# Weight pieces stored two to a block of 2 MB, the shares of one piece 128 KB apart instead of 64 KB

## The chip, the cores and the metric

The kernel runs on the 8 cores of one Trainium2 chip, all running the same program; each is given all the weights and its own part of the tokens. The metric is the device time in microseconds of the slowest core. Before the change it is 788.53 us (median of 3 runs, 786.92 to 788.89).

## The reference, cut to what matters

The block takes 256 tokens of width 2048 and mixes them twice: sparse attention beside a Mamba-2 scan, then an expert retrieval (PEER) in which each token gathers 8 x 16 expert rows.

```python
h = rmsnorm(x, attn_norm[l])
proj = h @ w_in[l]                      # q, kv, gates, z, xBC, dt, merge gates
...
merged = g[:, :, 0] * (o_nsa @ w_branch_nsa[l]) + g[:, :, 1] * (o_ssm @ w_branch_ssm[l])
x = x + merged @ w_out[l]
x = x + peer_ffn(rmsnorm(x, ffn_norm[l]), peer_w_q[l], peer_sub_keys[l], peer_u[l], peer_v[l])
```

In `peer_ffn` every token picks experts by a product key and takes `u[eb]` and `v[eb]`, rows of 2048 numbers. All data are float32, so one such row is 8 KB.

## The kernel before, in words

Each core computes 32 of the 256 tokens and reads, whatever it computes, the whole of the weight matrices. On the host these are cut into pieces of 128 x 2048 numbers (1 MB): an array of a kind (`w_q`, `w_x`, `w_wo` and so on) has the shape (number of pieces, 128, 2048), and piece `i` is one contiguous megabyte. One piece, `small`, is 128 x 1280.

The table `STREAM` fixes the order of the 181 pieces: `small`, then "heavy" pieces (`cmpk`, `cmpv`, `slck`, `wink`, `v`, `b`, `x`), which need three passes of TensorE, with "light" pieces (`q`, `z`, `mg0`, `mg1`, `c`, `bn`) put between them, then light ones alone (`bs`, `wo`, `wqa`, `wqb`). Pieces of one kind come in ascending number, but pieces of other kinds can stand between them.

SyncE issues one transfer per piece (line 319) into a ring of `SLOTS = 9` slots of 1 MB. Before the transfer of piece `n` it waits on the semaphore `piece_used` for `n - 8`, which TensorE raises with its last matmul on a piece. So up to nine pieces are on the way, landed, or in use. Heavy pieces are first split by ScalarE (L829, high part) and VectorE (L1095, low part), then multiplied at L351 or L368; light ones are multiplied straight from the ring at L392.

After the stream the same ring takes the rows of the experts: GpSimd issues 63 indirect transfers (L818) and four of a quarter each (L813), in each of which the 128 partitions fetch one row of 8 KB from `peer_u` or `peer_v` at an index that the tokens chose. VectorE takes dot products with the rows of `peer_u` (L1498), TensorE sums those of `peer_v` (L749).

Of the kernel before, what the change touches and what calls it, by code (L numbers as in the profile page):

```python
# [29 lines left out]
P = 128  # L30
# [31 lines left out]
SLOTS = 9  # L62
SMALL = SH + 3 * HEADS
QUARTERS, QUARTER = 4, 512
CHOICE_AT = 2
LEAD = 3
AFTER_X = 10
# [104 lines left out]
def build(nc, a):  # L172
    with ExitStack() as ctx:
# [3 lines left out]
        def sem(name):  # L177
            return ctx.enter_context(nc.semaphore(name))
# [51 lines left out]
        def slot_ap(n, width=PIECE):  # L230
            at = (n % SLOTS) * PIECE
            return ring[:, at:at + width]
# [24 lines left out]
        landed = [sem(f"landed{k}") for k in range(SLOTS)]  # L257
# [9 lines left out]
        def ev(name):  # L267

            if name not in E:
                E[name] = sem(name)  # L270
            return E[name]
# [39 lines left out]
        @block.sync  # L311
        def _(sp):
            for c in range(4):
                sp.dma_start(tok[:, c * 1024:(c + 1) * 1024], a["x_T"][c]).then_inc(x_in[c], 16)
            for n, (kind, i) in enumerate(STREAM):
                if n >= SLOTS:
                    sp.wait_ge(piece_used, n - SLOTS + 1)
                width = KT * SMALL if kind == "small" else PIECE
                sp.dma_start(slot_ap(n, width), a[kind][i]).then_inc(landed[n % SLOTS], 16)
            sp.wait_ge(ev("out_ready"), 1)  # L320
            sp.dma_start(a["out"], h2_row).then_inc(ev("stored"), 16)
            sp.wait_ge(ev("stored"), 16)
# [501 lines left out]
        def _(act):  # L824
# [203 lines left out]
            for e in range(EXPERTS):  # L1028
                if e == CHOICE_AT + 3:
                    act.wait_ge(ev("choice_in"), 2)  # L1030
# [14 lines left out]
        def _(v):  # L1045
# [376 lines left out]
            def best_keys(s):  # L1422
                v.wait_ge(ev("key_scores"), s + 1)
                v.wait_ge(ev("iota_made"), 1)
                st.apart(v.tensor_copy(sc, bank[5][:, 0:256]))
                v.nop().then_inc(ev("key_scores_kept"), 1)
                halves = [(sc[:, c * P:(c + 1) * P], sc2[:, c * P:(c + 1) * P], sv[:, c * 16:(c + 1) * 16],
                           si[:, c * 16:(c + 1) * 16]) for c in range(2)]

                for x, y, val, at in halves:  # L1430
                    st.mark(v.max(val[:, 0:8], x))
                st.wait()
                v.nop(nofuse=True)
                for x, y, val, at in halves:
                    st.mark(v.max_index(at[:, 0:8], val[:, 0:8], x))
                    st.mark(v.match_replace(y, val[:, 0:8], x, FLOOR))
                st.wait()
                v.nop(nofuse=True)
                for x, y, val, at in halves:
                    st.mark(v.max(val[:, 8:16], y))  # L1440
                st.wait()
                v.nop(nofuse=True)
                for x, y, val, at in halves:
                    st.mark(v.max_index(at[:, 8:16], val[:, 8:16], y))

                st.wait()
                v.nop(nofuse=True)

            def best_pairs():
                st.apart(v.tensor_tensor(mat(cand), rows(sv[:, 0:16]), cols(sv[:, 16:32]), ALU.add))  # L1450
                st.mark(v.tensor_copy(sif, si))
                st.apart(v.max(best[:, 0:8], cand))
                st.mark(v.max_index(pos[:, 0:8], best[:, 0:8], cand))
                st.apart(v.match_replace(cand2, best[:, 0:8], cand, FLOOR))
                st.apart(v.max(best[:, 8:16], cand2))
                st(v.max_index(pos[:, 8:16], best[:, 8:16], cand2))
                st.mark(v.tensor_scalar(pa, pos, 4, None, ALU.logical_shift_right))
                st(v.tensor_scalar(pb, pos, 15, None, ALU.bitwise_and))
                st.mark(v.tensor_copy(paf, pa))
                st(v.tensor_copy(pbf, pb))  # L1460
# [40 lines left out]
            def pick_own(e):  # L1501

                v.wait_ge(ev("acted"), e + 1)
                if e >= 4:
                    v.wait_ge(ev("v_used"), e - 3)
                v.tensor_scalar(pick[:, (e % 4) * OWN:(e % 4 + 1) * OWN], same[:, 0:OWN], act_row[:, e:e + 1],
                                choice_gate[:, e:e + 1], ALU.mult, ALU.mult).then_inc(ev("picked"), 1)
# [3 lines left out]
            for e in range(EXPERTS):  # L1511
                u_dot(e)
                if e > 0:
                    pick_own(e - 1)
                if e == CHOICE_AT:
                    best_keys(1)
                elif e == CHOICE_AT + 1:
                    best_pairs()
                elif e == CHOICE_AT + 2:
                    experts_of(1)  # L1520
# [27 lines left out]
    return w.reshape(KT // per, per, P, -1).transpose(0, 2, 1, 3).reshape(KT // per, P, -1)  # L1548


def columns(x):
    return x.reshape(-1, P).T


def spread(x):
    return np.broadcast_to(x, (P, x.shape[-1]))


def lay_out(x, attn_norm, w_in, gate_bias, nsa_cmp_pos, nsa_cmp_w1, nsa_cmp_b1, nsa_cmp_w2, ssm_conv_w, ssm_conv_b,
            ssm_dt_bias, ssm_a_log, ssm_d, ssm_norm, w_branch_nsa, w_branch_ssm, w_out, ffn_norm, peer_w_q,  # L1560
            peer_sub_keys, peer_u, peer_v, final_norm):

    at = np.cumsum([0, HEADS * HD, 6 * GROUPS * HD, 3 * HEADS, D, (X_T + 2 * B_T) * P, SH, 2 * D])
    q, kv, gates, z, xbc, dt, merge = (w_in[0][:, at[n]:at[n + 1]] for n in range(7))
    branch = lambda b, c: kv[:, (b * 2 + c) * GROUPS * HD:(b * 2 + c + 1) * GROUPS * HD]
    gates = gates.reshape(D, GROUPS, R, 3).transpose(0, 2, 1, 3).reshape(D, 3 * HEADS)
    cw = ssm_conv_w[0].reshape(CONV, X_T + 2 * B_T, P)
    par = np.concatenate([
        columns(attn_norm[0]), cw.transpose(2, 1, 0).reshape(P, -1), columns(ssm_conv_b[0]), nsa_cmp_b1[0].T,
        nsa_cmp_pos[0].transpose(2, 0, 1).reshape(P, 2 * CB), spread(ssm_dt_bias[0]), spread(ssm_a_log[0]),  # L1570
        spread(ssm_d[0]), nsa_cmp_w2[0].transpose(1, 0, 2).reshape(P, 2 * P)], axis=1)
    assert par.shape[1] == V_END
    shared = {
        "small": row_tiles(np.concatenate([dt, gates], axis=1), KT),
        "cmpk": feature_tiles(branch(0, 0)), "cmpv": feature_tiles(branch(0, 1)),
        "slck": feature_tiles(branch(1, 0)), "wink": feature_tiles(branch(2, 0)),
        "v": np.concatenate([row_tiles(branch(b, 1), 4) for b in (1, 2)]),
        "w1": nsa_cmp_w1[0].reshape(2, 4, 8, P, P).transpose(1, 3, 2, 0, 4).reshape(4, P, PIECE),
        "x": feature_tiles(xbc[:, 0:X_T * P]), "b": feature_tiles(xbc[:, X_T * P:(X_T + B_T) * P]),
        "c": row_tiles(xbc[:, (X_T + B_T) * P:], 4),  # L1580
        "q": row_tiles(q, 1), "z": row_tiles(z, 1), "mg0": row_tiles(merge[:, 0:D], 1), "mg1": row_tiles(merge[:, D:], 1),
        "bn": row_tiles(w_branch_nsa[0], 1), "bs": row_tiles(w_branch_ssm[0], 1), "wo": row_tiles(w_out[0], 1),
        "wqa": row_tiles(peer_w_q[0][:, 0:D // 2], 2), "wqb": row_tiles(peer_w_q[0][:, D // 2:], 2),
        "peer_u": peer_u[0],
        "peer_v": peer_v[0].reshape(-1, J, QUARTERS, P).transpose(0, 2, 1, 3).reshape(-1, D),
        "sub_keys": peer_sub_keys[0].transpose(3, 0, 1, 2).reshape(P, 2 * PH * NKEY),
        "blocks": (np.arange(J)[:, None] == np.arange(P)[None, :] // OWN).astype(np.float32),
        "row_par": np.concatenate([p.reshape(J, COLS) for p in (gate_bias[0, 0], gate_bias[0, 1], ssm_norm[0], ffn_norm[0],
                                                                final_norm)], axis=1),
    }  # L1590
    shared = {("w_" + n if n in AT_KINDS else n): np.ascontiguousarray(w) for n, w in shared.items()}
    each = []
    for core in range(CORES):
        table, key_table = core_tables(core)
        seen = np.concatenate([np.zeros((OWN_AT - core * OWN, D), np.float32), x[0][:(core + 1) * OWN]])
        each.append({"x": np.ascontiguousarray(seen.T.reshape(4, KT // 4, P, S).transpose(0, 2, 1, 3).reshape(4, P, KT // 4 * S)),
                     "given": np.pad(np.concatenate([par, table], axis=1), ((0, 0), (0, GIVEN - V_END - T_END))),
                     "key_table": key_table})
    return shared, each


AT_KINDS = {kind for kind, _ in STREAM}
# [17 lines left out]
```

## Time and profile before

| | us |
|---|---|
| median of 3 runs (lowest to highest) | 788.53 (786.92 to 788.89) |
| the profiled execution's own time | 788.83 |
| its span on the slowest core, core 5 | 787.1 |
| spans of the other cores | 782.7 to 787.0 |

A program on eight cores ends with its slowest core, so the page below is core 5's. "DMA" in a row is the mean busy share of that core's 16 DMA engines, and GB/s is what they moved. In rows of stretches of time, an engine's figure is its busy time in the stretch with its number of instructions behind it.

### The profile page before, as it was taken

The numbers are of one execution on the slowest core, as the hardware profiler recorded it, in microseconds if no ns is written. First come the engines' busy times: TensorE is split into PE (matmuls) and PEld (weight loads), VectorE is DVE, ScalarE is ACT, GpSimd is POOL, SyncE is SP. The second block draws the span as 40 slices with busy tenths as digits, with TensorE's granted clock in tenths as the row PEclk, the third lists the DMA queues.
The fourth block names the chain that finished last, engine by engine and source line by source line (L and its number), as shares of the span: only waits on it lengthen the run. The fifth ranks groups of instructions, "written<-read, shape, count | busy, mean of one in ns | idle before, by whom it ended". The sixth has DMA issues, their size and how long they took to land.

```text
span 787.1 us, 10111 instructions; the slowest of 8 cores (782.7 to 787.1 us)
## 1 busy us (share of the span) xinstructions
PE 560.4 (71%) x4391; PEld 352.4 (45%) x4391; DVE 328.9 (42%) x513; ACT 171.7 (22%) x236; POOL 80.4 (10%) x84
## 2 busy tenths in 40 slices
PE   5699999999899999999987566566643333222334
PEld 3587878766568787877761101002211110000112
DVE  4934571534546565754440100001338533344432
ACT  3523231341425634322332000001102100000001
POOL 1200000000000000000000000000035523322330
PEclk9899999999999999999996855556555555555555
DMA  8999999999999999999999999999999999999994
GB/s 268 335 338 341 321 338 346 340 340 314 347 340 339 326 344 339 342 342 335 329 343 340 342 329 342 336 342 343 335 338 340 342 336 336 338 332 344 340 334 174
DMA packets 36684, 261.17 MB, mean 332 GB/s; under 512 B 4208, under 2 KB 4212, under 8 KB 5408
## 3 DMA queue, kind: packets, MB, share of 16 engines
q1 hardware_dynamic: 26784, 191.77, 72.2%
q0 software_dynamic: 9664, 68.21, 25.4%
q8 instruction: 35, 0.57, 0.3%
q10 hardware_dynamic: 192, 0.55, 0.3%
q14 instruction: 9, 0.07, 0.0%
HBM read 260.25 MB, written 0.26 MB: 331 GB/s over the span
## 4 chain that ended last, share of the span: by engine, by line
DMA 52%; PE 39%; DVE 5%; issue 2%; ACT 2%; POOL 0%; SPq 0%; DVEq 0%; POOLq 0%
PE bank L351 21%; DMA ring_sb<-peer_v,expert_sb 12%; PE bank L392 8%; DMA ring_sb<-w_wo 7%; DMA ring_sb<-peer_u,expert_sb 6%; DMA ring_sb<-w_wqb 4%; DMA ring_sb<-w_wqa 3%; DMA ring_sb<-w_bn 3%; DMA ring_sb<-w_bs 3%; DMA ring_sb<-w_wink 3%; DMA ring_sb<-w_b 3%; DMA ring_sb<-w_v 3%; DMA ring_sb<-w_x 2%; PE bank L368 1%; DMA tok_sb<-x 1%
## 5 line engine op out<-in xcount | busy, mean ns | idle before, releaser
L1095 DVE TENSOR_TENSOR ring_lo_sb<-ring_sb,w_hi_sb 128x2048 fp32r<-128x2048 f32 x44 | 100.8, 2291 | 163.8 <-ACT w_hi_sb L829 163.5
L749 PE MATMUL bank<-ring_sb,pick_sb 128*32 128x256 f32 x496 | 60.0, 634 | 125.7 <-DMA ring_sb<-peer_v,expert_sb 125.7
L829 ACT ACTIVATE w_hi_sb<-ring_sb 128x2048 fp32r<-128x2048 f32 x44 | 84.1, 1911 | 184.2 <-DMA ring_sb<-w_x 73.5
L392 PE MATMUL bank<-ring_sb,late_sb 128*32 128x512 f32 (+1 forms) x512 | 84.7, 792 | 53.2 <-DMA ring_sb<-w_wo 17.4
L1498 DVE CUSTOM_DVE_ANT_0 ring_sb<-ring_sb,kT_sb 128x2048 f32<-128x2048 f32 x32 | 73.3, 2292 | 104.7 <-DMA ring_sb<-peer_u,expert_sb 104.5
L749 PEld LDWEIGHTS bank<-ring_sb,pick_sb 128*32 128x32 f32 x496 | 18.4, 158 | 167.3 <-DMA ring_sb<-peer_v,expert_sb 153.0
L351 PEld LDWEIGHTS bank<-h_hi_sb,w_hi_sb 128*128 128x128 f32 x576 | 71.8, 193 | 35.5 <-issue 30.4
L351 PE MATMUL bank<-h_hi_sb,w_hi_sb 128*128 128x256 f32 x576 | 79.2, 291 | 7.3 <-ACT w_hi_sb L829 6.5
L351 PE MATMUL bank<-h_lo_sb,w_hi_sb 128*128 128x256 f32 x576 | 76.2, 286 | 0.0
L351 PE MATMUL bank<-h_hi_sb,ring_lo_sb 128*128 128x256 f32 x576 | 75.0, 283 | 0.0
L351 PEld LDWEIGHTS bank<-h_lo_sb,w_hi_sb 128*128 128x128 f32 x576 | 73.1, 196 | 0.0
L351 PEld LDWEIGHTS bank<-h_hi_sb,ring_lo_sb 128*128 128x128 f32 x576 | 71.8, 192 | 0.0
L392 PEld LDWEIGHTS bank<-ring_sb,late_sb 128*32 128x32 f32 x512 | 16.7, 147 | 117.5 <-DMA ring_sb<-w_wo 41.2
L392 PE MATMUL bank<-ring_sb,h_end_sb 128*32 128x512 f32 x512 | 63.0, 599 | 0.0
L818 POOL DMA_INDIRECT ring_sb<-peer_u,expert_sb x32 | 31.5, 983 | 201.8 <-DVE expert_sb L1473 159.7
L1034 ACT ACTIVATE act_row_sb<-dot_sb 128x1 f32<-128x1 f32 x32 | 6.4, 202 | 167.8 <-DVE dot_sb L1498 167.8
L818 POOL DMA_INDIRECT ring_sb<-peer_v,expert_sb x31 | 34.2, 1102 | 72.8 <-DVE dot_sb L1498 64.1
L798 POOL DMA_DIRECT2D late_sb<-row_par x1 | 0.5, 518 | 380.3 <-PE bank L351 380.3
L1280 DVE SCALAR_TENSOR_TENSOR conv_buf_sb<-bank,given_sb,conv_buf_sb 128x255 f32<-128x255 f32 (+2 forms) x60 | 28.9, 482 | 2.1
L392 PEld LDWEIGHTS bank<-ring_sb,h_end_sb 128*32 128x32 f32 x512 | 12.9, 109 | 24.1 <-issue 22.5
L392 PE MATMUL bank<-ring_sb,qT_sb 128*32 128x512 f32 x128 | 18.8, 714 | 4.3 <-DMA ring_sb<-w_bn 4.3
L1401 DVE TENSOR_TENSOR late_sb<-bank,own_x_sb 128x512 f32<-128x512 f32 x1 | 0.7, 691 | 48.8 <-PE bank L392 48.8
(262 smaller groups left out, 487.4 us busy)
## 6 DMA issues: line engine op xcount, KB each, us to landing
ring_sb<-w_mg SPq DMA_DIRECT2D x32, 1024.0 KB, 16.4
ring_sb<-w_q SPq DMA_DIRECT2D x16, 1024.0 KB, 12.5
ring_sb<-w_z SPq DMA_DIRECT2D x16, 1024.0 KB, 18.6
ring_sb<-w_x SPq DMA_DIRECT2D x16, 1024.0 KB, 16.0
ring_sb<-w_bn SPq DMA_DIRECT2D x16, 1024.0 KB, 22.3
ring_sb<-w_bs SPq DMA_DIRECT2D x16, 1024.0 KB, 26.2
ring_sb<-w_wo SPq DMA_DIRECT2D x16, 1024.0 KB, 26.0
ring_sb<-w_v SPq DMA_DIRECT2D x8, 1024.0 KB, 22.2
```

The source lines that it names most:

```text
L351: mm = pe.matmul(bank[o % 2][:, 0:S], w[:, k * P:(k + 1) * P], x[:, k * S:(k + 1) * S], start=(part == 0 and k == 0), stop=(part == 2 and ...
L368: mm = pe.matmul(bank[st][:, :], x[:, kt * S + st * P:kt * S + (st + 1) * P], w[:, k * 512:(k + 1) * 512], start=(quarter == 0 and part == ...
L392: mm = pe.matmul(b[j * OWN:(j + 1) * OWN, 0:cols], lhs(kt), w[:, at:at + cols], start=(kt == 0), stop=(kt == KT - 1 and kind not in bias_r ...
L749: mm = pe.matmul(bank[h][j * OWN:(j + 1) * OWN, 0:S].rearrange("p (q c) -> p q c", q=2), pick[:, (e % 4) * OWN:(e % 4 + 1) * OWN], by_bloc ...
L798: pool.dma_start(norm_rows, a["row_par"][:, 2 * COLS:]).then_inc(ev("norms_in"), 16)
L818: pool.indirect_dma_start(slot_ap(n), None, a["peer_" + kind], bass.IndirectOffsetOnAxis(ap=expert[:, e:e + 1], axis=0))\
L829: return act.activation(out, x, ACT.Copy)
L1034: act.activation(act_row[:, e:e + 1], dot[:, e:e + 1], ACT.Gelu).then_inc(ev("acted"), 1)
L1095: v.tensor_tensor(lo_ap(n), slot_ap(n), hi_of(m).bitcast(F32), ALU.subtract).then_inc(lo_ready, 1)
L1280: ins = v.scalar_tensor_tensor(out[:, back:S], u[:, 0:S - back], w(CONV - 1 - back), out[:, back:S], ALU.mult, ALU.add)
L1401: v.tensor_tensor(x2_row, own_bank("wo")[:, :], own_x[:, :], ALU.add).then_inc(ev("x2_ready"), 1)
L1498: v.tensor_tensor_reduce(out=slot_ap(n), in0=slot_ap(n), in1=h_rep, scale=1.0, scalar=0.0, op0=ALU.mult, op1=ALU.add, accum_out=dot[:, e:e ...
```

## The change

`by_twos` takes pieces 2m and 2m+1 of a kind, cuts each into 16 shares of 8 rows (64 KB), and stores share 0 of the first, share 0 of the second, share 1 of the first, and so on. A piece is then no longer contiguous: it is 16 runs of 64 KB whose starts lie 128 KB apart, within a block of 2 MB, and its partner fills the gaps. The source of a transfer becomes `a[kind][i // 2][:, i % 2]`, of shape (16, 8, 2048). The piece `small`, the tokens, the parameters and the expert tables stay as they are. The order of the pieces, the slots and every wait stay too.

```diff
+SHARES = 16
...
                 width = KT * SMALL if kind == "small" else PIECE
-                sp.dma_start(slot_ap(n, width), a[kind][i]).then_inc(landed[n % SLOTS], 16)
+                src = a[kind][i] if kind == "small" else a[kind][i // 2][:, i % 2]
+                sp.dma_start(slot_ap(n, width), src).then_inc(landed[n % SLOTS], 16)
...
+def by_twos(w):
+
+    return w.reshape(w.shape[0] // 2, 2, SHARES, P // SHARES, -1).transpose(0, 2, 1, 3, 4)
...
-    shared = {("w_" + n if n in AT_KINDS else n): np.ascontiguousarray(w) for n, w in shared.items()}
+    shared = {("w_" + n if n in AT_KINDS else n): np.ascontiguousarray(w if n == "small" or n not in AT_KINDS else by_twos(w))
+              for n, w in shared.items()}
```

The instructions of SyncE at the start of the stream, before (a name is the ring or token buffer, then the array in memory, then the shape that the transfer writes):

```order
1 L314 DMA tok_sb<-x 128x1024 x4
2 L319 DMA ring_sb<-w_small 128x1280
3 L319 DMA ring_sb<-w_cmpk 128x2048
4 L319 DMA ring_sb<-w_q 128x2048
5 L319 DMA ring_sb<-w_cmpk 128x2048
6 L319 DMA ring_sb<-w_q 128x2048 x2
```

And the same place now:

```order
1 L315 DMA tok_sb<-x 128x1024 x4
2 L321 DMA ring_sb<-w_small 128x1280
3 L321 DMA ring_sb<-w_cmpk 128x1x2048
4 L321 DMA ring_sb<-w_q 128x1x2048
5 L321 DMA ring_sb<-w_cmpk 128x1x2048
6 L321 DMA ring_sb<-w_q 128x1x2048 x2
```

No instruction moved, on this engine or another. The patterns of the 180 transfers have three dimensions in place of two: 128 x 1 x 2048 on the side of the ring, 16 x 8 x 2048 on that of memory.

## Rows read from the trace of the kernel before

**Rows 1.** The page, 40 slices of the span and the sum of all packets.
```profile
PE   5699999999899999999987566566643333222334
DMA  8999999999999999999999999999999999999994
GB/s 268 335 338 341 321 338 346 340 340 314 347 340 339 326 344 339 342 342 335 329 343 340 342 329 342 336 342 343 335 338 340 342 336 336 338 332 344 340 334 174
DMA packets 36684, 261.17 MB, mean 332 GB/s; under 512 B 4208, under 2 KB 4212, under 8 KB 5408
```

**Rows 2.** The page, DMA queues: packets, MB, share of 16 engines.
```profile
q1 hardware_dynamic: 26784, 191.77, 72.2%
q0 software_dynamic: 9664, 68.21, 25.4%
```

**Rows 3.** Core 5 in stretches by stage: length, busy us per engine, clock, DMA share, GB/s.
```profile
30.00:133.00 103.00, 101.06 (x910) 83.23 (x912) 50.66 (x70) 30.90 (x32) 1.33 (x1) 1.00 1.00 337
133.00:234.00 101.00, 95.08 (x587) 68.82 (x583) 48.43 (x53) 33.19 (x31) 0.00 (x0) 0.98 1.00 336
234.00:367.00 133.00, 132.33 (x1076) 108.30 (x1080) 78.11 (x112) 54.63 (x79) 0.00 (x0) 0.99 1.00 338
367.00:430.00 63.00, 54.51 (x396) 35.81 (x392) 22.96 (x29) 19.81 (x28) 1.09 (x2) 0.92 1.00 337
430.00:590.00 160.00, 96.44 (x700) 22.88 (x692) 21.00 (x68) 7.19 (x14) 7.61 (x8) 0.57 1.00 338
620.00:760.00 140.00, 42.55 (x352) 13.09 (x352) 57.56 (x69) 4.67 (x23) 46.47 (x48) 0.50 0.99 338
```

**Rows 4.** Core 5, chain of waits in time: start us, us, what.
```profile
54.55 5.94 PE bank L351 x48
...
176.68 21.82 DMA ring_sb<-w_v
...
499.67 26.62 DMA ring_sb<-w_wo
...
721.93 25.50 DMA ring_sb<-peer_v,expert_sb
```

**Rows 5.** Core 5, stretches of 20 us in the stream, columns as in Rows 3.
```profile
80.00:100.00 20.00, 20.00 (x167) 15.98 (x165) 10.91 (x14) 4.98 (x5) 0.00 (x0) 1.00 0.98 318
120.00:140.00 20.00, 19.61 (x217) 16.68 (x216) 5.87 (x7) 3.68 (x3) 0.00 (x0) 0.94 1.01 346
160.00:180.00 20.00, 20.00 (x120) 15.70 (x120) 7.06 (x4) 6.34 (x8) 0.00 (x0) 0.91 1.00 317
260.00:280.00 20.00, 20.00 (x160) 15.87 (x159) 12.09 (x19) 12.59 (x19) 0.00 (x0) 1.00 0.99 326
```

**Rows 6.** Core 4, the same stretches.
```profile
80.00:100.00 20.00, 20.00 (x166) 15.98 (x165) 10.01 (x12) 4.98 (x5) 0.00 (x0) 1.00 1.00 324
160.00:180.00 20.00, 19.02 (x119) 14.45 (x119) 6.23 (x4) 5.40 (x8) 0.00 (x0) 1.00 1.00 319
260.00:280.00 20.00, 20.00 (x159) 15.87 (x158) 12.68 (x19) 13.20 (x19) 0.00 (x0) 1.00 0.99 324
```

**Rows 7.** Core 5, SyncE's queue at the start: start us, us, line, operation, names.
```profile
4.16 0.53 SPq L319 DMA_DIRECT2D ring_sb<-w_cmpk  x1
8.41 2.69 SPq L319 DMA_DIRECT2D ring_sb<-w_q  x2
32.09 0.33 SPq L319 DMA_DIRECT2D ring_sb<-w_cmpk  x1
```

**Rows 8.** The page, transfers: count, KB each, median us from issue to landing.
```profile
ring_sb<-w_x SPq DMA_DIRECT2D x16, 1024.0 KB, 16.0
ring_sb<-w_wo SPq DMA_DIRECT2D x16, 1024.0 KB, 26.0
ring_sb<-peer_u,expert_sb POOLq DMA_INDIRECT x32, 25.4
```

## The prediction

> **What bounds the kernel now.** I read the slices of the page first. From the second slice to the last but one the DMA engines stand at 9, which means 90% or more, whatever TensorE does: its row falls from 9 to between 2 and 4 in the second half, and DMA's stays [rows 1]. So I read the transfers next. 261.17 MB are moved [rows 1]; at the 338 GB/s of the steady stretches [rows 3] that is 773 us of a span of 787.1, and the other 14 us are the ramp at the start and the tail (first slice 268 GB/s, last 174) [rows 1]. The stages say the same: from 30 to 590 us the weights stream at a DMA share of 1.00 and 336 to 338 GB/s, and from 620 to 760 us the expert rows come at 0.99 and 338 GB/s [rows 3].
>
> The chain of waits then tells where a faster transfer would be felt. From about 30 to 133 us and from 234 to 367 us it runs through matmuls, 5.94 us for the 48 of a heavy piece, and TensorE is busy 101.06 of 103 and 132.33 of 133 us; elsewhere it runs through transfers of `w_v`, `w_wo`, `peer_v` of 22 to 27 us each [rows 3, 4]. So there are two kinds of stretch: led by TensorE, 103 + 133 = 236 us, and led by DMA, 101 + 63 + 160 = 324 us of the stream and all of the gathers.
>
> **What the change touches.** 180 of the 181 pieces, 1 MB each, are 188.7 of the 191.77 MB on the hardware queue [rows 2], or 188.7 / 338 = 558 us of DMA time. The 68.21 MB of the software queue, nearly all of them expert rows, are laid out as before.
>
> **Part by part.**
> *Packets.* A row of a piece is 2048 x 4 = 8192 B in both layouts. 180 x 128 rows make 23,040 packets of 8 KB before, and should after. Bytes and packets: 0 us.
>
> *Issuing.* The source pattern has a third dimension. One issue takes 0.33 us in the steady stream, and at the start 0.53 us alone and 2.69 us for two back to back, 1.35 each [rows 7]. The new form stands in no row. Lower bound: it costs less than now, at best 0.33 us less each, and even that gains nothing, since SyncE then waits for a slot anyway. Upper bound: 1.35 us each. A megabyte takes 1.05 / 338 = 3.1 us to move, so SyncE still keeps up, and what hides the extra 1.0 us is the depth of the ring: a piece of `w_wo` is on its way 26.0 us, that is 26.0 / 3.1 = 8.4 pieces deep, a piece of `w_x` 16.0 us or 5 deep [rows 8]. An issue later by 1.0 us leaves it 8 or 5 deep. If that cover were gone the price would be 180 x 1.0 = 180 us, but it would take a ring of one or two slots. At the start, eight pieces issued at 1.35 us each end near 4.2 + 10.8 = 15 us in place of 11.1 [rows 7]; by then the tokens and the first pieces are queued, and TensorE's first heavy matmul on a piece stands later, near 32 us, where the ring is first refilled [rows 7]. I take 0 us, bounds 0 and +1 us (the last for a ramp that begins one issue later).
>
> *Rate.* Everything hangs on this term: whether 16 DMA engines, each reading 64 KB in a run, are served better or worse when their runs start 128 KB apart. No row has this spacing, so I bound it by the nearest ones. The strongest is a comparison that the kernel makes itself. In the stream the shares lie 64 KB apart, in perfect order; in the gathers each of 128 rows of 8 KB lies wherever a token's choice put it. The first runs at 336 to 338 GB/s, the second at 338 [rows 3], with nearly the same time to landing at full depth, 26.0 and 25.4 us [rows 8]. Two arrangements as different as these give one rate, so at this load the rate seems not to depend on where 8 KB rows lie. The new arrangement lies between the two in kind. Value taken: 338 GB/s, 0 us.
>
> Bounds of this term. The best 20 us of the stream ran at 346 GB/s, the worst at 317, with 318 and 326 beside it [rows 5]. Upwards: all 558 us at 317 would be 558 x (338/317 - 1) = +37 us, and all of it is paid, since the DMA engines have no idle time in which to catch up, even where TensorE leads. Downwards: at 346 the DMA time shrinks by 558 x (1 - 338/346) = 12.9 us. Of that the stretches led by DMA pass on their part, 324 x 0.023 = 7.5 us; in the 236 us led by TensorE it only fills the ring, and what a fuller ring gives back later is at most the remaining 5.4 us. So -13 to +37, and the value is the one nearest to the row with another arrangement, the gathers.
>
> **Sum.** Packets 0, issuing 0, rate 0: 788.83 us for the profiled execution (span 787.1), and the median of the runs shown is 0.3 us below it. I forecast 788.5 us.
>
> **The Trainium skill on this.** The steady rate of 338 GB/s belongs to a core whose neighbours all stream too. The Trainium skill, "DMA: Bandwidth & Descriptors", section "Latency and other measured facts", has a rule against this change: copies slow down when rows lie large powers of two apart, 207 GB/s at a pitch of 512 KiB where 214 is full, and 164 at 2 MiB. No run here shows such a pitch. Taken over unchanged at 207/214 it would make the stream longer by 558 x 0.034 = 19 us, 807 us in all, against 0 by the gathers; its smallest pitch is four times this one, which is why I give it little weight.
>
> **Rivals.**
> *Slower: the wider spacing makes shares collide.* The mechanism would be that runs that start 128 KB apart are served by fewer parts of the memory at a time than runs 64 KB apart. For it: slow stretches exist, and cores 4 and 5 have them together (324 and 318, 319 and 317, 324 and 326 GB/s in the same 20 us) [rows 5, 6], so what is slow there lies outside one core, and can depend on which addresses meet. Against it: the gathers at 338, and that a piece's partner, which fills its gaps, is often on the way at the same time in a queue 5 to 8 deep. Price: the three slow stretches lost (20 + 21 + 12) GB/s x 20 us = 1.06 MB, 3.1 us; twice as many of them give 792 us. Every 1% of rate costs 5.6 us, so it decides from a rate 0.4% lower, 336.6 GB/s. At the rate of the slow stretches throughout it is 825 us.
>
> *Faster: the wider spacing removes meetings.* The same slow stretches are read the other way: if they come from shares 64 KB apart, they go. Then the 3.1 us come back, 785.4 us; at 346 GB/s throughout it is 776 to 781. For it: the gathers' 140 us hold their full 338, while core 5's slow stretches shown lie in the stream. Against it: the page's slices of the gathers also dip, to 332 in one of 20 us [rows 1], and in the stretches led by TensorE a gain is only stored in the ring.
>
> *The change doesn't do what it says.* If the engines don't take 8 neighbouring rows each, the distances in memory are others than the change names, and the time is again 788.5. A worse form is that the source's 16 x 8 rows are divided over fewer engines. By the Trainium skill, "DMA: Bandwidth & Descriptors", section "Why a DMA increments its semaphore by 16 and not by 1", the number is the largest up to 16 that divides the slowest dimension of both sides, here 128 and 16, so 16 as before. Half the engines would give the stream half its rate, +558 us; I give that next to nothing.
>
> **How the numbers follow.** No measurable change 0.55 (the misdirected layout, with its like time, included), slower by collisions 0.25, faster 0.20. About 0.3%, or 2.4 us, is what a measurement of this kernel can tell from none; so faster means under 786.2 and slower over 790.9. The likeliest case has its own range of 786.5 to 790.5, which is the spread of the runs shown with the +1 us of issuing. From the slower case I take in up to 797 (a rate 1.5% lower), from the faster one down to 782 (two such gains of 3.1 us); beyond them I leave under 1 in 10 on either side, and above it about 0.05 for collisions at a rate 3% lower or worse, 807 us and more.
>
> **What would show each step right or wrong.** Packets: 26,784 on the hardware queue and 191.77 MB as before. Issuing: SyncE's transfers longer than 0.33 us but `w_wo` still 25 to 26 us on the way; if its time to landing falls while the DMA share falls below 0.99 in the stretch from 430 to 590 us, the issue is what is late. Rate: 336 to 338 GB/s from 30 to 590 us and 338 from 620 to 760. The forecast is wrong if the stream's stretches differ from these by more than 2 GB/s at a DMA share of 1.00; if the slow stretches are gone from core 5 and from its neighbour, the faster rival holds, if there are more or deeper ones, the slower. Gathers that change their rate too would speak for a cause other than the layout of the pieces.

## The result: a quarter slower, and where the time went

The changed kernel takes 989.1 us (median of 4 runs, 979.03 to 995.02) against 788.58 us before, 1.2506 times as long, 95% interval 1.2402 to 1.2609. The forecast was no change. Medians are of all runs of a kernel, and the ratios leave out runs that fell in a slower state, here one of the four.

The page of the changed kernel, on its slowest core, core 0: the slices of TensorE, of DMA, and what the DMA engines moved, then all packets, the two large queues, and the shares of the chain of waits.

```profile
span 984.5 us, 10111 instructions; the slowest of 8 cores (914.5 to 984.5 us)
...
PE   3986877877788977996776574444454343333334
...
DMA  9999999999999999999999999999999999999996
GB/s 236 232 249 245 242 242 246 262 270 265 265 258 259 257 255 261 262 253 244 247 238 237 246 230 237 237 242 242 243 243 241 257 344 344 336 330 343 341 364 268
DMA packets 36684, 261.17 MB, mean 265 GB/s; under 512 B 4208, under 2 KB 4212, under 8 KB 5408
## 3 DMA queue, kind: packets, MB, share of 16 engines
q1 hardware_dynamic: 26784, 191.77, 79.3%
q0 software_dynamic: 9664, 68.21, 20.1%
...
DMA 71%; PE 20%; DVE 3%; issue 2%; ACT 2%; SPq 0%; POOL 0%; DVEq 0%; POOLq 0%
```

The same packets and bytes as before [rows 1, 2], and the DMA engines are as busy as before. But for the first 31 slices they move 230 to 270 GB/s, where 314 to 347 stood after the first slice. The break is sharp: from slice 33 to the last but one, when the expert rows are gathered, 330 GB/s and more are back. So the whole loss lies in the transfers that the change touched. The stages, with the columns of [rows 3]:

```profile
30.00:310.00 280.00, 219.23 (x1502) 171.54 (x1503) 100.78 (x124) 66.08 (x66) 1.33 (x1) 0.90 1.01 253
310.00:510.00 200.00, 166.67 (x1221) 133.88 (x1220) 83.47 (x121) 56.84 (x81) 0.00 (x0) 0.90 1.01 253
510.00:610.00 100.00, 61.29 (x444) 32.14 (x444) 18.35 (x30) 16.20 (x24) 1.09 (x2) 0.70 1.01 237
610.00:765.00 155.00, 72.68 (x408) 14.52 (x408) 12.09 (x47) 5.51 (x10) 0.00 (x0) 0.52 1.01 241
800.00:950.00 150.00, 47.39 (x408) 15.02 (x400) 75.08 (x126) 8.78 (x32) 52.44 (x51) 0.51 0.99 339
```

At about 248 GB/s the 188.7 MB take 761 us in place of 558, 203 us more; the two spans differ by 197. A DMA share of 1.01 says only that the engines had a packet in hand. It does not say that memory was what they waited for.

The chain of waits of the changed kernel, in time (start us, us, what), runs through transfers in stretches that TensorE led before:

```profile
47.23 30.65 DMA ring_sb<-w_cmpv
...
87.86 37.68 DMA ring_sb<-w_slck
...
347.29 28.71 DMA ring_sb<-w_x
...
632.22 37.20 DMA ring_sb<-w_wo
```

Before, this chain ran through matmuls from 30 to 133 us [rows 3, 4]. TensorE keeps short stretches of the chain, 20% of the span in all, where the page of the kernel before has:

```profile
DMA 52%; PE 39%; DVE 5%; issue 2%; ACT 2%; POOL 0%; SPq 0%; DVEq 0%; POOLq 0%
```

Landing takes longer too: the transfers of the page, median us to landing, against 16.0 and 26.0 [rows 8].

```profile
ring_sb<-w_x SPq DMA_DIRECT2D x16, 1024.0 KB, 28.7
...
ring_sb<-w_wo SPq DMA_DIRECT2D x16, 1024.0 KB, 36.9
```

For `w_wo`, which the DMA engines led before as well, that is 1.42 times as long, near the 338/248 = 1.36 of the rate. `w_x` takes 1.79 times as long: most of it came in a stretch led by TensorE, where the queue was only 5 pieces deep.

One more row differs, the issuing on SyncE (min, median and max in ns):

```profile
L321 SPq DMA_DIRECT2D ring_sb<-w_mg x32: 536/536/537, 226.8 to 442.7; - x32
```

Each issue now takes 0.54 us in place of 0.33 [rows 7]. With a queue 8 or more pieces deep this can't explain a stream that needs 4.2 us a piece.

### The profile page after: what moved, and what is told of

It is laid out like the page before. It is cut to its first block, busy times and chain, and to the rows that moved or that the text cites. A ratio compares the mean times of both kernels' runs of the same rounds, so it can differ in the third digit from the quotient of the medians.

```text
span 984.5 us, 10111 instructions; the slowest of 8 cores (914.5 to 984.5 us)
## 1 busy us (share of the span) xinstructions
PE 610.0 (62%) x4391; PEld 388.7 (39%) x4391; DVE 327.7 (33%) x513; ACT 171.0 (17%) x236; POOL 79.2 (8%) x84
## 3 DMA queue, kind: packets, MB, share of 16 engines
q1 hardware_dynamic: 26784, 191.77, 79.3%
## 4 chain that ended last, share of the span: by engine, by line
DMA 71%; PE 20%; DVE 3%; issue 2%; ACT 2%; SPq 0%; POOL 0%; DVEq 0%; POOLq 0%
DMA ring_sb<-w_x 12%; PE bank L353 11%; DMA ring_sb<-peer_v,expert_sb 9%; DMA ring_sb<-w_wo 8%; DMA ring_sb<-peer_u,expert_sb 5%; DMA ring_sb<-w_wqb 5%; DMA ring_sb<-w_bn 4%; DMA ring_sb<-w_bs 4%; DMA ring_sb<-w_slck 4%; PE bank L394 4%; DMA ring_sb<-w_wqa 4%; DMA ring_sb<-w_v 3%; DMA ring_sb<-w_wink 3%; DMA ring_sb<-w_b 3%; DMA ring_sb<-w_cmpv 3%; DMA ring_sb<-w_w 3%
## 5 line engine op out<-in xcount | busy, mean ns | idle before, releaser
L394 PE MATMUL bank<-ring_sb,late_sb 128*32 128x512 f32 (+1 forms) x512 | 89.9, 825 | 108.7 <-DMA ring_sb<-w_wo 34.7
L353 PE MATMUL bank<-h_hi_sb,w_hi_sb 128*128 128x256 f32 x576 | 98.5, 337 | 72.2 <-ACT w_hi_sb L831 67.9
L353 PEld LDWEIGHTS bank<-h_hi_sb,w_hi_sb 128*128 128x128 f32 x576 | 90.2, 239 | 102.1 <-issue 93.5
L353 PE MATMUL bank<-h_lo_sb,w_hi_sb 128*128 128x256 f32 x576 | 85.3, 308 | 0.0
L353 PEld LDWEIGHTS bank<-h_lo_sb,w_hi_sb 128*128 128x128 f32 x576 | 83.3, 221 | 0.0
L820 POOL DMA_INDIRECT ring_sb<-peer_v,expert_sb x31 | 31.3, 1011 | 73.4 <-DVE dot_sb L1500 57.0
L370 PE MATMUL bank<-w_hi_sb,h_hi_sb 128*128 128x512 f32 x64 | 20.2, 467 | 16.9 <-ACT w_hi_sb L831 12.1
L370 PEld LDWEIGHTS bank<-w_hi_sb,h_hi_sb 128*128 128x128 f32 x64 | 13.3, 218 | 26.7 <-ACT w_hi_sb L831 24.1
```

The lines of the kernel that those rows point to most:

```text
L353: mm = pe.matmul(bank[o % 2][:, 0:S], w[:, k * P:(k + 1) * P], x[:, k * S:(k + 1) * S], start=(part == 0 and k == 0), stop=(part == 2 and ...
L370: mm = pe.matmul(bank[st][:, :], x[:, kt * S + st * P:kt * S + (st + 1) * P], w[:, k * 512:(k + 1) * 512], start=(quarter == 0 and part == ...
L394: mm = pe.matmul(b[j * OWN:(j + 1) * OWN, 0:cols], lhs(kt), w[:, at:at + cols], start=(kt == 0), stop=(kt == KT - 1 and kind not in bias_r ...
L820: pool.indirect_dma_start(slot_ap(n), None, a["peer_" + kind], bass.IndirectOffsetOnAxis(ap=expert[:, e:e + 1], axis=0))\
```

## The experiments

The kernels ran on several chips, on which the kernel before takes 786 to 802 us; each is compared with the runs of the kernel before on its own chip.

### Spacing or form of the pattern

The change did two things at once: it moved the shares apart, and it gave the source a third dimension. Four kernels separate them. All diffs are against the changed kernel.

**Shares 72 KB apart, three dimensions.**
```diff
-    return w.reshape(w.shape[0] // 2, 2, SHARES, P // SHARES, -1).transpose(0, 2, 1, 3, 4)
+    return np.pad(w.reshape(w.shape[0], SHARES, P // SHARES, -1), ((0, 0), (0, 0), (0, 1), (0, 0)))
...
-                src = a[kind][i] if kind == "small" else a[kind][i // 2][:, i % 2]
+                src = a[kind][i] if kind == "small" else a[kind][i][:, 0:P // SHARES]
```


> The pattern of three dimensions is kept, but the shares of a piece start 72 KB apart: each 64 KB share is followed by one unused row of 8 KB, and a piece is no longer paired. Theory A (the spacing of 128 KB is what slows the reads): the stream returns to 336 to 338 GB/s and the time to 788 us, within 1%. Theory B (the three-dimensional pattern itself makes each transfer slower, whatever it reads): the stream stays at 230 to 270 GB/s and the time near 990 us. If the rate rises over 338 GB/s, spacing already cost something before, at 64 KB.

Measured: 1006.01 us (4 runs), 1.2609 times the kernel before (1.2529 to 1.2689). The spacing is nearly the old one, and it is as slow as the change.

**Rows 16 KB apart, two dimensions.**
```diff
-    return w.reshape(w.shape[0] // 2, 2, SHARES, P // SHARES, -1).transpose(0, 2, 1, 3, 4)
+    return w.reshape(w.shape[0] // 2, 2, P, -1).transpose(0, 2, 1, 3)
```


> Two pieces share a block of 2 MB row by row: rows of one piece are 16 KB apart and the starts of its 16 shares again 128 KB, but the pattern has two dimensions as before. Theory A (spacing of the shares): slow as the changed kernel, 230 to 270 GB/s and 940 to 1000 us. Theory B (form of the pattern): 338 GB/s and 788 us.

Measured: 797.31 us (one run) beside 798.78 for the kernel before, no difference. Eight-row shares start 128 KB apart here, and nothing is lost.

**Shares 136 KB apart, three dimensions** (one unused row behind each pair of shares).
```diff
-                src = a[kind][i] if kind == "small" else a[kind][i // 2][:, i % 2]
+                src = a[kind][i] if kind == "small" else a[kind][i // 2][:, i % 2 * 8:i % 2 * 8 + 8]
...
-    return w.reshape(w.shape[0] // 2, 2, SHARES, P // SHARES, -1).transpose(0, 2, 1, 3, 4)
+    w = w.reshape(w.shape[0] // 2, 2, SHARES, P // SHARES, -1).transpose(0, 2, 1, 3, 4)
+    w = w.reshape(w.shape[0], SHARES, 2 * P // SHARES, -1)
+    return np.pad(w, ((0, 0), (0, 0), (0, 1), (0, 0)))
```


> The changed layout with one unused row of 8 KB behind each pair of shares, so that shares start 136 KB apart, three dimensions. Theory A1 (what hurts is that the starts agree in their low address bits up to 128 KB): 336 to 338 GB/s again and 788 us. Theory A2 (what hurts is the distance or the 2 MB extent of a piece): as slow as the changed kernel, about 990 us. Theory B (form): about 990 us too.

Measured: 1024.84 us (one run).

**Shares 256 KB apart, three dimensions.**
```diff
-                src = a[kind][i] if kind == "small" else a[kind][i // 2][:, i % 2]
+                src = a[kind][i] if kind == "small" else a[kind][i // 4][:, i % 4]
...
-    return w.reshape(w.shape[0] // 2, 2, SHARES, P // SHARES, -1).transpose(0, 2, 1, 3, 4)
+    return w.reshape(w.shape[0] // 4, 4, SHARES, P // SHARES, -1).transpose(0, 2, 1, 3, 4)
```


> Pieces by fours in blocks of 4 MB, shares 256 KB apart, three dimensions. Theory A1 (common low bits): slower again than at 128 KB, since one more address bit is the same in all 16 shares; by the step from 64 to 128 KB, 338 to about 245 GB/s, the stream would fall to some 150 to 200 GB/s and the time to 1150 to 1500 us. Theory B (form): the same as the changed kernel, about 990 us.

Measured: 982.51 us (one run). From 100 to 300 us of each kernel, columns as in [rows 3], the last three being clock, DMA share and GB/s. The one of 72 KB:

```profile
100.00:300.00 200.00, 159.70 (x1062) 121.13 (x1060) 77.56 (x109) 45.25 (x44) 0.00 (x0) 0.91 1.01 264
```
Rows of 16 KB in two dimensions:
```profile
100.00:300.00 200.00, 190.53 (x1404) 148.04 (x1404) 102.85 (x158) 73.31 (x90) 0.00 (x0) 0.98 1.00 337
```
136 KB:
```profile
100.00:300.00 200.00, 148.29 (x976) 114.52 (x974) 71.98 (x104) 41.32 (x43) 0.00 (x0) 0.87 1.02 237
```
256 KB:
```profile
100.00:300.00 200.00, 155.73 (x1035) 117.17 (x1037) 76.55 (x106) 44.96 (x44) 0.00 (x0) 0.91 1.02 259
```

72, 128, 136 and 256 KB all run at 237 to 264 GB/s (128 KB at 253 in the stages above), in no order with the spacing. Spacing is ruled out as the cause; every kernel with the source 16 x 8 x 2048 is slow.

### Not the third dimension either, but its outermost count of 16

**Interleaved by 2 rows: 64 x 2 x 2048**, against the changed kernel:
```diff
-    return w.reshape(w.shape[0] // 2, 2, SHARES, P // SHARES, -1).transpose(0, 2, 1, 3, 4)
+    return w.reshape(w.shape[0] // 2, 2, 64, 2, -1).transpose(0, 2, 1, 3, 4)
```


> Two pieces interleaved by 2 rows in place of 8, so that the source has 64 x 2 rows of 8 KB in place of 16 x 8, still three dimensions; an engine's 8 rows begin 128 KB from the next engine's as before. Theory P: if the third dimension makes each engine take 8 neighbouring partitions, the outer count does not matter: near 1000 us. Theory G: near 1000 us too. If the time is 798 us, it was the outer count of 16 and not the third dimension.

Measured: 807.81 us beside 802.23 (one run). Both theories had said about 1000 us, and both missed. Two cores, 6 and 7, ran at 287 and 291 GB/s from 262 to 352 us while the other six held 333 to 335; there TensorE was busy all 90 us at a granted clock of 0.81 and the DMA share was 0.93, so TensorE led. In two of its three runs on this chip the kernel before has the same two cores as its slowest. The other six have spans of 794.3 to 796.6 us. So a pattern of three dimensions can run at full rate.

**Interleaved by 4 rows: 32 x 4 x 2048**, against the changed kernel:
```diff
-    return w.reshape(w.shape[0] // 2, 2, SHARES, P // SHARES, -1).transpose(0, 2, 1, 3, 4)
+    return w.reshape(w.shape[0] // 2, 2, 32, 4, -1).transpose(0, 2, 1, 3, 4)
```


> Two pieces interleaved by 4 rows: a source of 32 x 4 rows of 8 KB, three dimensions, the runs of 4 rows 64 KB apart in place of 32 KB. If 16 as the outermost count forces each engine to take 8 neighbouring partitions, and any larger count that divides into runs of 4 leaves the usual assignment, this is as fast as the kernel before: 336 to 338 GB/s, within 1%. If a count of 64 or more is needed, it is slow like the changed kernel, 940 to 1010 us.

Measured: 796.21 us beside 798.83, 0.9972 (0.9956 to 0.9988). SyncE's row is nearly that of the changed kernel, 0.535 us an issue:

```profile
L321 SPq DMA_DIRECT2D ring_sb<-w_mg x32: 534/535/536, 175.8 to 347.1; - x32
```

So the slower issue costs nothing, the third dimension costs nothing, and between an outermost count of 32 and one of 16 the stream loses a quarter of its rate. If a piece is divided among the engines along its outermost dimension, a count of 32 still allows runs of 4 rows, and a count of 16 doesn't.

### Who meets whom: ports of the ring

That points to the other end of the transfer. By the Trainium skill, "SBUF — State Buffer", section "Door 1: The DMA port swizzle (why `[64,N]` ≈ `[32,N]`)", partitions lie behind 16 ports in runs of 4, and p and p + 32 share one. By the Trainium skill, "DMA: Bandwidth & Descriptors", section "The descriptor swizzle", each engine of an ordinary transfer of 128 partitions takes the 4 + 4 partitions of one port. If a source of 16 x 8 makes engine e take partitions 8e to 8e + 7 instead, two engines whose partitions lie 32 apart are on one port as long as they are at the same row, and the 16 engines are on 8 ports. No run here reads an engine's partitions directly; the next ones test what would follow. I call this theory P.

**The halves, two dimensions**, against the kernel before:
```diff
-                sp.dma_start(slot_ap(n, width), a[kind][i]).then_inc(landed[n % SLOTS], 16)
+                for half in range(2):
+                    rows = slice(half * 64, half * 64 + 64)
+                    sp.dma_start(slot_ap(n, width)[rows], a[kind][i][rows]).then_inc(landed[n % SLOTS], 16)
```
(the waits on `landed` count 32 per piece, here and in the next kernel)

> The kernel before, contiguous pieces and two-dimensional patterns, but each piece is moved by two transfers, partitions 0 to 63 and then 64 to 127. Theory P (ports: in the slow form the 16 engines write to the ring through half of the memory-side ports at a time): here all 16 engines write into one half of the partitions at a time too, 4 rows each, then into the other half, so the slowdown should come back without any third dimension: 230 to 270 GB/s in the stream and 950 to 1020 us. Theory G (a three-dimensional pattern costs more in itself, per packet): 336 to 338 GB/s, 798 us.

Measured: 985.24 us beside 802.23, 1.23 times.

**Its control, two transfers of 128 partitions and half of the columns**, against the kernel before:
```diff
-                sp.dma_start(slot_ap(n, width), a[kind][i]).then_inc(landed[n % SLOTS], 16)
+                for half in range(2):
+                    cols = slice(half * width // 2, (half + 1) * width // 2)
+                    sp.dma_start(slot_ap(n, width)[:, cols], a[kind][i][:, cols]).then_inc(landed[n % SLOTS], 16)
```


> Control for the last: the kernel before with two transfers per piece as well, but all 128 partitions and half of the columns each, so packets of 4 KB. Both theories: the number of transfers does not matter, 320 to 338 GB/s and 798 to 830 us (a little more if packets of 4 KB are slower). If this is at 1000 us as well, the last run shows nothing on the ports.

Measured: 820.69 us, 1.023 times (1.0148 to 1.0313). The GB/s of the halves in 40 slices:

```profile
GB/s 226 227 229 230 239 239 230 229 230 234 235 234 234 243 245 244 243 240 247 246 248 243 239 249 262 263 276 277 271 278 280 275 326 340 342 329 343 423 421 230
```
and of the control:
```profile
GB/s 256 270 304 319 323 313 321 321 317 327 318 312 323 332 319 285 329 307 321 326 327 329 323 330 331 332 324 320 324 310 312 341 337 343 326 336 339 339 337 232
```

The contiguous pieces of the kernel before, in two dimensions, show the changed kernel's rate as soon as a transfer covers only one half of the partitions. Twice the number of transfers, with packets of 4 KB in place of 8, costs 2%.

**Engines shifted by 4 rows**, against the changed kernel:
```diff
+            for slot, engines in ((6, 12), (7, 8), (8, 4)):
+                sp.dma_start(slot_ap(slot)[0:4 * engines], a["q"][0][0:engines, 0, 0:4]).then_inc(ev("shifted"), 16)
             for n, (kind, i) in enumerate(STREAM):
+                if n == 6:
+                    sp.wait_ge(ev("shifted"), 48)
```


> The changed kernel with three small extra transfers ahead of the stream, of 4 rows for 12, 8 and 4 engines (0.79 MB in all), which leave engines 0 to 3 and 8 to 11 four rows behind the other eight; everything else as in the changed kernel. Theory P: engines that shared a port now alternate; the stream should start well above the changed kernel's 232 to 249 GB/s of the first slices, at 290 GB/s or more, and may drift back later: 800 to 950 us. Theory G: nothing changes, the first slices stay at 230 to 250 GB/s and the time near 1000 us, 3 us more for the extra bytes.

Measured: 935.31 us (two runs), 1.1659 times the kernel before (1.1443 to 1.1876). The early rate was to be 290 GB/s or more; from 35 to 55 us the eight cores ran at 246 to 317, 283 in the mean, so that part was missed. Because only a part of the loss is back, it was run again beside the changed kernel and a control.

> The changed kernel once more, to stand on the same chip as the two shifted ones: 1.23 to 1.27 times the kernel before, first full slices of the stream at 225 to 250 GB/s.

> The shift by 4 rows once more, beside the changed kernel. Theory P (ports): 4 to 8% faster than the changed kernel, early slices of the stream at 250 to 320 GB/s.

**Engines shifted by 8 rows**, `0:8` in place of `0:4` and `8 * engines` in place of `4 * engines`:

> Control of the shift: the same three extra transfers for 12, 8 and 4 engines, but of 8 rows each (1.57 MB in all), so that the engines are moved against one another by whole shares and those that share a port still meet in the same rows. Theory P: no gain, the changed kernel's time plus the 5 us of the extra bytes, early slices at 225 to 250 GB/s. If what helped was only that the engines were moved apart at all, or the extra transfers themselves, this gains as much as the shift by 4 rows.

Measured on one chip, with the kernel before at 798.83 us: the changed kernel 998.36 us (968 to 1017), shifted by 4 rows 950.44 (946 to 981; 1.1897 times the kernel before, 1.1813 to 1.1981), shifted by 8 rows 1001.7 (974 to 1016). GB/s from 35 to 55 us, soon after the shift, in the windows of cores 0 to 7:

| | core 0 | 1 | 2 | 3 | 4 | 5 | 6 | 7 |
|---|---|---|---|---|---|---|---|---|
| changed kernel | 232 | 229 | 235 | 242 | 239 | 236 | 239 | 231 |
| shifted by 4 rows | 276 | 263 | 262 | 252 | 279 | 278 | 308 | 294 |
| shifted by 8 rows | 238 | 240 | 233 | 227 | 284 | 232 | 254 | 228 |

The row of core 0 in the kernel shifted by 4:

```profile
35.00:55.00 20.00, 20.00 (x167) 17.18 (x164) 7.66 (x4) 6.32 (x7) 0.00 (x0) 0.97 1.02 276
```
and in the one shifted by 8:
```profile
35.00:55.00 20.00, 15.54 (x175) 13.29 (x176) 11.80 (x8) 9.37 (x11) 2.67 (x2) 0.83 1.01 238
```

Every core gains with 4 rows, 277 GB/s in the mean against 235, and with 8 rows only two gain more than 11 GB/s (4 and 6). A core can also start higher by itself: in the first profile of the changed kernel core 6 has 274 in the same stretch. The stream's layout, patterns and packets are the same in both shifted kernels; what differs is the size of the three small transfers, and so which rows the engines are at together. That a period of 8 rows with two halves of 4 is what matters fits theory P, and nothing tested on the side of memory has it, since shares at 72 to 256 KB behaved alike. On time alone the gain is weaker: the ranges overlap, and from 235 to 435 us the cores of the changed kernel and of both shifted ones run at means of 264 to 278 GB/s, so the advantage is one of the first part of the stream.

**Sixteen partitions at a time**, against the kernel before (eight transfers a piece, and the waits on `landed` count 128):
```diff
-                sp.dma_start(slot_ap(n, width), a[kind][i]).then_inc(landed[n % SLOTS], 16)
+                for part in range(8):
+                    rows = slice(part * 16, part * 16 + 16)
+                    sp.dma_start(slot_ap(n, width)[rows], a[kind][i][rows]).then_inc(landed[n % SLOTS], 16)
```


> The kernel before with each piece moved by eight transfers of 16 partitions, one row of 8 KB per engine, two dimensions. Theory P (ports): the 16 engines now write at a time into a quarter of the ports in place of the half of the 64-partition transfers, so the rate starts at about half of those 225 to 245 GB/s, 110 to 125, drifting up to some 160: 1400 to 1900 us. If the 64-partition transfers were slow only because of their form, the limit here is SyncE's issuing, 8 x 0.58 = 4.6 us a piece, 226 GB/s: 1050 to 1150 us.

Measured: 1079.71 us (one run), in the other theory's range. From its page, core 3:

```profile
GB/s 197 168 169 175 194 211 207 200 202 208 210 229 229 235 239 231 238 236 224 220 231 220 215 214 230 221 220 218 226 225 245 260 287 330 341 341 335 398 421 297
...
DMA 40%; SPq 37%; PE 12%; issue 5%; ACT 2%; DVE 2%; POOL 2%; DVEq 0%; POOLq 0%
```

SyncE's queue has 37% of the chain, so later slices are bound in part by issuing, and the time decides little. The early slices of 168 to 175 GB/s at a DMA share of 1.03 are lower than any of the halves, but far above the 110 to 125 expected.

**The halves, shifted**, against the kernel of halves:
```diff
+            sp.dma_start(slot_ap(8)[0:8 * 4], a["q"][0:8, 0:4]).then_inc(ev("shifted"), 16)
...
+                if n == 8:
+                    sp.wait_ge(ev("shifted"), 16)
```
(by 8 rows: `0:8 * 8` and `0:8`)

> The two transfers of 64 partitions per piece once more, to stand beside the shifted ones: 1.20 to 1.27 times the kernel before, first full slices at 220 to 245 GB/s.

> The same with one small transfer of 4 rows for each of 8 engines ahead of the stream (0.26 MB). Theory P: these eight engines are then one half-transfer behind the other eight, so that eight write to the lower 64 partitions while eight write to the upper, and all ports are in use: the early slices rise to 280 GB/s or more, and the time falls by 5% or more against the unshifted one. If the transfers of 64 partitions are slow in themselves, by their form or number, nothing changes.

> Control: the small transfer has 8 rows for each of the 8 engines (0.52 MB), so that they are a whole piece behind and meet the others in the same half again. Theory P: no gain, early slices at 220 to 245 GB/s, the time of the unshifted one within its spread of 2%.

Measured: unshifted 986.9 us (944 to 1047), shifted by 4 rows 1006.95 (982 to 1023), by 8 rows 999.19 (982 to 1023). From 35 to 55 us the eight cores run at 224 to 234, 224 to 243 and 223 to 230 GB/s. The shift does nothing to this rate, and the times spread too far to add to it: a miss for theory P as I had put it. I had assumed that engines 0 to 7 and 8 to 15 meet. If in a transfer of 64 partitions neighbouring engines meet, a shift of eight engines as a block leaves each pair together; that is an argument and not a measurement.

**How long one packet took.** The traces also hold the duration of every packet of 8 KB. From 35 to 95 us, all eight cores together:

| kernel | median ns | up to 330 ns | 400 to 650 ns | over 650 ns |
|---|---|---|---|---|
| before | 309 | 70% | 15% | 9% |
| 32 x 4 x 2048 (first run) | 309 | 67% | 18% | 8% |
| changed kernel, 16 x 8 x 2048 | 560 | 0% | 98% | 0% |
| the same, shares 72 KB apart | 554 | 0% | 96% | 0% |
| the same, shifted by 4 rows (second run) | 488 | 5% | 78% | 0% |
| the same, shifted by 8 rows | 558 | 3% | 91% | 0% |
| halves (first run) | 568 | 0% | 95% | 0% |
| sixteen partitions | 644 | 0% | 53% | 47% |

A packet that nothing holds up takes about 312 ns: that is the median on core 5 of the halves from 925 to 960 us, when its neighbour had ended, and 16 x 8192 B / 312 ns is the 420 GB/s of that stretch. In the fast forms two packets in three take this time, and what is lost is lost in a tail of long waits. On core 5, with its neighbour gone, the tail is gone too, so it comes with what the neighbour draws from the memory. In the slow forms of the table none does unless the engines were shifted. In the changed kernel hardly any takes more than twice as long, either: 99% stay within 625 ns, and 2 x 312 is 624. So waiting for memory, which in the fast forms shows as a tail over 650 ns, is by these durations not what slows the changed kernel. Its packets look as if two engines took turns at one outlet, and with sixteen partitions at a time more than two. Which engines these are, and that the outlet is a port of the ring, the durations don't tell.

### The spacing by itself

**Interleaved by fours, 4 rows each: 32 x 4 x 2048, runs 128 KB apart**, against the changed kernel:
```diff
-                src = a[kind][i] if kind == "small" else a[kind][i // 2][:, i % 2]
+                src = a[kind][i] if kind == "small" else a[kind][i // 4][:, i % 4]
...
-    return w.reshape(w.shape[0] // 2, 2, SHARES, P // SHARES, -1).transpose(0, 2, 1, 3, 4)
+    return w.reshape(w.shape[0] // 4, 4, 32, 4, -1).transpose(0, 2, 1, 3, 4)
```


> Four pieces interleaved by 4 rows, 32 x 4 rows of 8 KB, the runs of 4 rows 128 KB apart in place of 32 KB in the kernel before. The engines take their usual partitions, so this shows the spacing by itself. If the 0.3% of the interleaving by twos came from the wider spacing, it is at least as large here, 0.993 to 0.998; if spacing does not matter, 0.998 to 1.002.

> The interleaving by twos and 4 rows once more with more rounds, beside the one by fours: 0.9956 to 0.9988 if the earlier gain is real, around 1.000 if it was the chip's spread.

Measured with 10 more runs each: by fours 786.75 us beside 786.54, 1.0003 (0.9994 to 1.0012); by twos 785.86, 0.9993 (0.9983 to 1.0004). The first gain of 0.3% is not there on this chip. The kernel by fours in two stages, the stream's end and the gathers, 339 and 338 GB/s as in [rows 3]:

```profile
430.00:590.00 160.00, 96.16 (x730) 23.70 (x722) 24.71 (x71) 8.88 (x18) 11.92 (x11) 0.60 1.00 339
620.00:760.00 140.00, 43.06 (x360) 13.09 (x352) 55.33 (x66) 4.46 (x22) 44.52 (x46) 0.50 0.99 338
```

Moving the runs of a piece four times as far apart is worth 0 ± 0.1%. No version beats the kernel before clearly.

## Why the prediction was wrong, step by step

- **What bounds the kernel: right.** The stream is bound by the transfers, a loss of rate is paid in full, even where TensorE led: 203 us by the rate, 197 us in the span.
- **Packets: right.** 26,784 packets and 191.77 MB on the hardware queue, as forecast.
- **Issuing: right in size and effect.** 0.54 us in place of 0.33, within the bound of 1.35; with 0.535 us and an outermost count of 32 the kernel is as fast as before.
- **Rate: this step failed.** The prediction took 338 GB/s with bounds of 317 and 346, and it is 237 to 253. For the thing it asked, spacing in memory, its value was right: 1.0003 at 128 KB. But it asked about one side only. The comparison with the gathers holds memory addresses against each other, and neither the old stream nor the gathers has the new shape of source. What that shape does to the rate was a term that the sum didn't have, and it is the whole 200 us. The step also took it that each engine reads 64 KB in a run before the change, which only the last rival doubts; no row showed it, and the split of theory P has two runs of 4 rows in its place. The new shape stood in front of the reader, 128x1x2048 where 128x2048 was, and was priced at SyncE's issue alone.
- **The bounds of the rate.** They came from slow and fast stretches of one and the same form, and a form that the trace doesn't show can lie outside them. The measured rate is 64 to 80 GB/s below the lowest row [rows 5].
- **The rival of collisions** forecast the right sign at 0.25, but by luck: its mechanism is refuted, as shares 72 KB apart are as slow as shares 256 KB apart, and its price of 792 us, 825 at the end, was far too low. The sign that the prediction gave for it, more or deeper slow stretches, would have been taken for its proof; only the kernels with other spacings tell the two apart.
- **The rival that the change doesn't do what it says** came nearest. It named a different grouping of rows among engines, but gave it the same time, because it thought of distances in memory and not of the ring. The count of engines did stay 16: the DMA share is 1.01 of 16 engines.
- **The row-pitch rule** of the Trainium skill, "DMA: Bandwidth & Descriptors", section "Latency and other measured facts", got little weight; at 128 KB between runs no run here shows a loss.

**What is shown and what stays open.** Shown: the loss comes with the outermost count of 16 in the source and not with 32 or 64 (64 in one run), whatever the spacing; half-piece transfers of 64 partitions have the same loss without it; in the 16 x 8 form it shrinks early in the stream when engines are moved by 4 rows and hardly by 8; and its packets take up to twice the 312 ns of an undisturbed one, with almost none of the longer waits of the fast forms. Argued, with the Trainium skill's port map: that in this form an engine takes 8 neighbouring partitions, and pairs of engines meet at a port. Open: which engines meet in the transfers of 64 partitions, where the shift did nothing, and how the rate falls with fewer ports than 8.

## What to carry to other kernels

A change of layout in memory is also a change of the transfer's pattern: look at the shape that is issued on both sides, and count a new outermost dimension as a term of its own, with the rate as its unknown. For a load into 128 partitions like this one keep the outermost count of the source at 32 or more, in runs of 4 rows or fewer, as in the forms that ran at full rate here, and don't cut it into halves of 64 partitions. And a DMA share near 1.00 does not tell what the engines wait for; read it with GB/s beside it, and ask what the two sides of the transfer could give.

## What the runs showed of the hardware that was not expected

- The 16 x 8 form costs a quarter of the rate, 338 to about 248 GB/s with all cores streaming, at an unchanged number of packets.
- A core gathers faster than 338 GB/s when its neighbour draws less. In the halves core 5 reads 421 GB/s from 925 to 960 us, after core 4 had ended at 914.1, and the sixteen-partition kernel shows the same in its last slices, after core 2 had ended. In the changed kernel core 3 gathers at 409 from 732 to 755 us while core 2 draws 259. The row of core 5 in the halves:

```profile
925.00:960.00 35.00, 12.26 (x105) 3.97 (x108) 17.60 (x21) 1.42 (x7) 14.30 (x14) 0.50 1.01 421
```

As an estimate, 16 engines two by two at one outlet would give half of it, 211. The changed kernel's cores run at 227 to 274 from 35 to 55 us, somewhat above, as if the two did not meet all of the time.
- In a slow form the rate wanders, and cores that run the same program end far apart, 914.5 to 984.5 us, where they were within 5 us before. The page of core 3 of the changed kernel shows it, from 227 up to 314 GB/s in the stream:

```profile
GB/s 242 227 229 230 234 238 259 254 242 254 258 260 280 314 314 298 305 302 290 297 283 264 261 256 260 263 274 305 310 315 297 309 409 346 341 345 335 340 341 239
```

Since the metric is the slowest core, such drift makes a loss of rate dearer than its mean.
